# A two-layer hybrid decoder trunk: output projection in plain float32, three expert loads moved ahead of it

**Trace summary.** The page is one execution under the profiler, slowest core; times in us unless marked ns, Lnnn a source line. Parts: engine busy times, 40 slices in busy tenths (PEclk is TensorE's granted clock), DMA queues, the critical chain, the costliest instruction groups (busy, mean ns, idle before and its releaser), DMA issues.

```text
span 1229.1 us, 25332 instructions
## 1 busy us (share of the span) xinstructions
PE 1203.0 (98%) x10411; PEld 625.6 (51%) x10413; DVE 561.5 (46%) x1554; ACT 347.1 (28%) x717; POOL 127.6 (10%) x173
## 2 busy tenths in 40 slices
PE   9999999999999999999999999999999999999995
PEld 8886843344344343433398868344334443443341
DVE  5888653333333333333388877433333333333334
ACT  5667411111111111111275673111111111111111
POOL 2662200000000000000045431000000000000000
PEclk9999999999999999999999999999999999999999
DMA  9544899999999999999945529999999999999994
GB/s 362 198 175 182 331 408 427 426 426 426 426 427 424 429 426 426 425 427 426 377 168 196 221 106 409 406 427 426 426 428 426 425 427 425 427 426 426 425 428 188
DMA packets 43289, 454.90 MB, mean 370 GB/s; under 512 B 5296, under 2 KB 6064, under 8 KB 8880
## 3 DMA queue, kind: packets, MB, share of 16 engines
q1 hardware_dynamic: 42608, 452.29, 88.5%
q10 hardware_dynamic: 576, 1.05, 0.2%
HBM read 452.27 MB, written 1.05 MB: 369 GB/s over the span
## 4 chain that ended last, share of the span: by engine, by line
PE 79%; DVE 9%; DMA 7%; ACT 3%; issue 1%; POOL 1%; ACTq 0%; DVEq 0%; POOLq 0%
PE banks L1105 34%; PE banks L1132 17%; PE banks L1078 7%; DMA expert_weights<-in_moe_w 5%; PE banks L1143 5%; PE banks L1118 2%; PE banks L1022 1%; PE banks L969 1%; DVE prob L1783 1%; PE banks L1059 1%; PE banks L971 1%; PE banks L970 1%; ACT prob L1380 1%; ACT piece_hi L1307 1%; PE banks L671 1%
## 5 line engine op out<-in xcount | busy, mean ns | idle before, releaser
L1105 PE MATMUL banks<-expert_weights,gathered 128*64 128x512 f32 x1520 | 340.3, 595 | 1.7 <-DMA expert_weights<-in_moe_w 1.7
L1105 PEld LDWEIGHTS banks<-expert_weights,gathered 128*64 128x64 f32 x1520 | 105.2, 137 | 230.0 <-issue 230.0
L1132 PE MATMUL banks<-expert_weights,hT 128*32 128x512 f32 x1600 | 182.0, 595 | 2.3 <-DVE gathered L1972 2.3
L1987 DVE TENSOR_TENSOR sig<-sig,banks 128x256 f32<-128x256 f32 (+1 forms) x66 | 27.2, 413 | 340.9 <-ACT sig L1497 340.9
L1510 ACT ACTIVATE y_hi<-banks,gate_slot 128x512 fp32r<-128x512 f32 x126 | 86.6, 687 | 289.9 <-PE banks L1132 289.9
L1997 DVE SCALAR_TENSOR_TENSOR y_lo<-banks,gate_slot,y_hi 128x512 fp32r<-128x512 f32 x126 | 94.6, 751 | 160.6 <-ACT y_hi L1510 160.6
L1497 ACT ACTIVATE sig<-banks 128x256 f32<-128x256 f32 x64 | 24.6, 384 | 409.9 <-PE banks L1105 409.9
L1078 PEld LDWEIGHTS banks<-hot,x_part 128*128 128x128 bf16 x3072 | 93.3, 98 | 50.3 <-issue 50.3
L1132 PEld LDWEIGHTS banks<-expert_weights,hT 128*32 128x32 f32 x1600 | 47.6, 109 | 108.9 <-issue 108.1
L1078 PE MATMUL banks<-hot,x_part 128*128 128x64 bf16 x3072 | 100.7, 193 | 0.0
L1569 POOL TENSOR_TENSOR piece_lo<-pieces,piece_hi 128x256 fp32r<-128x256 f32 x112 | 90.7, 847 | 72.4 <-ACT piece_hi L1307 58.7
(11 more groups left out here) (262 smaller groups left out, 1527.3 us busy)
## 6 DMA issues: line engine op xcount, KB each, us to landing
expert_weights<-in_moe_w SPq DMA_DIRECT2D x132, 2048.0 KB, 24.2
expert_weights_in_ring<-in_moe_w SPq DMA_DIRECT2D x20, 2048.0 KB, 23.8
pieces<-in_pieces SPq DMA_DIRECT2D x32, 1024.0 KB, 5.8
expert_weights<-in_moe_w SPq DMA_DIRECT2D x26, 1024.0 KB, 9.5
expert_weights_in_rows<-in_moe_w SPq DMA_DIRECT2D x22, 1024.0 KB, 23.1
expert_weights_in_x<-in_moe_w SPq DMA_DIRECT2D x22, 1024.0 KB, 23.9
expert_weights_in_ring<-in_moe_w SPq DMA_DIRECT2D x8, 1024.0 KB, 9.7
shared_weights<-in_ws SPq DMA_DIRECT2D x2, 3072.0 KB, 12.2
```

Source lines behind the costliest of these rows:

```text
L1105: mm = pe.matmul(C[e * PAIR:(e + 1) * PAIR, :], xgT[:, d, e * PAIR:(e + 1) * PAIR], w[e][:, part], start=(d == 0), stop=(d == KD - 1))
L1132: mm = pe.matmul((A, B)[c][to:to + SLOTS, :], hT[:, f, of_:of_ + SLOTS], W[QUARTERS + c][e][:, f * 512:(f + 1) * 512], start=(f == 0), sto ...
```

**Old kernel.**

| | us |
|---|---|
| three runs, median (lowest to highest) | 1230.74 (1230.63 to 1232.79) |
| profiled execution, its span | 1229.1 |
| TensorE (PE) busy | 1203.0 (98%) |
| VectorE (DVE) busy | 561.5 (46%) |
| ScalarE (ACT) busy | 347.1 (28%) |
| GpSimd (POOL) busy | 127.6 (10%) |
| mean DMA rate | 370 GB/s |

**Task.**

```python
def _token_mixer(x, w_in, ..., w_out):
    p = _split_columns(x @ w_in)                      # 1024 -> all heads' columns
    o = jnp.concatenate([o_fox, o_nsa, o_dsa], -1)    # 16 heads x 64 = 1024
    return o @ w_out                                  # the output projection

for l in range(DEPTH):                                # DEPTH = 2
    mix = _token_mixer(x, w_in[l], ...)
    x = _layer_norm(ALPHA * x + mix, ln1_g[l], ln1_b[l])
    ffn = _moe(x, ...)                                # 64 experts, 1024 -> 2 x 256 -> 1024
    x = _layer_norm(ALPHA * x + ffn, ln2_g[l], ln2_b[l])
```

**Change tried.** The four pieces of the output projection and the heads are no longer split: one float32 matmul of 128x512 takes the place of the three, and it reads the piece and `xT` themselves. The splitting work goes away: four casts on ScalarE, the halves on VectorE (three pieces), one piece on GpSimd, and the heads' parts. The slots of the parts are therefore free once the input projection is over, and the loads 4, 5 and 6 of the experts are issued there, ahead of the attention's end; the two first quarters stay behind the output projection.

```diff
-LO_VECTOR = (1, 2, 3, 6, 14, 15, 16)
+LO_VECTOR = (1, 2, 3, 6)
...
                     sp.wait_ge(*at(proj, 2 * N_IN_PIECES))
                     load_half(3, 0)
+                    for k in (4, 5, 6):
+                        load(k)
...
                     sp.wait_ge(*at(mix, 2 * TT - 1))
-                    load_first_quarter(0)
-                    load(4)
+                    for e in range(2):
+                        load_first_quarter(e)
                     sp.wait_ge(*at(mix, 2 * TT))
-                    load_first_quarter(1)
                     load_half(3, 1)
-                    load(5)
-                    load(6)
...
                     def out_product(t, c, ks):
...
                         for k in ks:
-                            pe.matmul(out_, x_hi[:, k, cols], hi[:, :, k, :], start=(k == 0), stop=False, skip_group_check=True)
-                            pe.matmul(out_, x_hi[:, k, cols], lo[:, :, k, :], start=False, stop=False, skip_group_check=True)
-                            mm = pe.matmul(out_, x_lo[:, k, cols], hi[:, :, k, :], start=False, stop=(k == KD - 1), skip_group_check=True)
+                            mm = pe.matmul(out_, xT[:, k, cols], both[:, :, k, :], start=(k == 0), stop=(k == KD - 1), skip_group_check=True)
...
-                        pe.wait_ge(*at(heads_split, k + 1))
+                        pe.wait_ge(*at(o_sb, k + 1))
...
-                    split_hi(SPLIT_OUT[0])
...
-                    split_hi(SPLIT_OUT[1])
...
-                    split_hi(SPLIT_OUT[2])
...
-                    split_last_hi(0)
...
-                            split_last_hi(1)
...
-                        own.link(G.tensor_copy(x_hi[:, o, :], xT[:, o, :]))
-                        G.tensor_tensor(x_lo[:, o, :], xT[:, o, :], x_hi[:, o, :].bitcast(F32), ALU.subtract).then_inc(heads_split, 1)
...
-                    split_lo(14)
...
-                        if 5 <= u < 9:
-                            split_out(2 + (u - 5) // 2, (u - 5) % 2)
```

More of the change, by code:

```diff
@@ L33 @@
 SPLIT_IN = [n for n, (what, c) in enumerate(STREAM) if what == "in" and c >= 1]
-SPLIT_OUT = [n for n, (what, c) in enumerate(STREAM) if what == "out"]
-SPLIT = SPLIT_IN + SPLIT_OUT
+OUT_AT = [n for n, (what, c) in enumerate(STREAM) if what == "out"]
+SPLIT = SPLIT_IN
 HI_RING = 4
 LAST_IN_SLOT = STREAM.index(("in", 10)) % RING
-assert LAST_IN_SLOT not in [n % RING for n in SPLIT_OUT]
-LO_VECTOR = (1, 2, 3, 6, 14, 15, 16)
+assert LAST_IN_SLOT not in [n % RING for n in OUT_AT]
+LO_VECTOR = (1, 2, 3, 6)
 LO_POOL = [n for n in SPLIT if n not in LO_VECTOR]
@@ L357, in build @@
         hi_ready, lo_dve, lo_pool = sem("piece_hi_ready", 1 + len(SPLIT)), sem("piece_lo_by_vector", len(LO_VECTOR)), sem("piece_lo_by_gpsimd", len(LO_POOL))
-        heads_split = sem("heads_split", KD)
         def landed(k, c):
@@ L394, in hi_free, with pair_of @@
                 eng.wait_ge(*at(proj, 2 * c + 2))
-        def lo_pair(n):
+        def pair_of(n, slots):
             a, b = sorted((PLACE_IN_RING[n % RING], PLACE_IN_RING[(n + 1) % RING]))
             assert a == PLACE_IN_RING[n % RING]
-            return lo_ring[:, a:b + 1:b - a]
+            return slots[:, a:b + 1:b - a]
         def flat_piece(t):
             return t[:, :, :].rearrange("p k c -> p (k c)")
-        def hi_slot(n):
-            return (SPLIT.index(n) - SPLIT.index(SPLIT_OUT[0])) % HI_RING
         def hi_of(n):
-            return hi_ring[:, hi_slot(n)]
+            return hi_ring[:, SPLIT.index(n) % HI_RING]
         def score_bank(u):
@@ L964, in out_product @@
                         cols = slice(t * P, (t + 1) * P)
-                        first = SPLIT_OUT[2 * c]
-                        hi, lo = hi_ring[:, hi_slot(first):hi_slot(first) + 2], lo_pair(first)
                         out_ = mixed_out(t, c).rearrange("p (n c) -> p n c", n=2)
+                        both = pair_of(OUT_AT[2 * c], ring)
                         for k in ks:
-                            pe.matmul(out_, x_hi[:, k, cols], hi[:, :, k, :], start=(k == 0), stop=False, skip_group_check=True)
-                            pe.matmul(out_, x_hi[:, k, cols], lo[:, :, k, :], start=False, stop=False, skip_group_check=True)
-                            mm = pe.matmul(out_, x_lo[:, k, cols], hi[:, :, k, :], start=False, stop=(k == KD - 1), skip_group_check=True)
+                            mm = pe.matmul(out_, xT[:, k, cols], both[:, :, k, :], start=(k == 0), stop=(k == KD - 1), skip_group_check=True)
                         return mm
                     def out_early(c, k):
-                        pe.wait_ge(*at(heads_split, k + 1))
+                        pe.wait_ge(*at(o_sb, k + 1))
                         if k == 0:
-                            for n in (2 * c, 2 * c + 1):
-                                parts_ready(pe, SPLIT_OUT[n])
+                            for n in OUT_AT[2 * c:2 * c + 2]:
+                                pe.wait_ge(*at(piece_ld[n % RING], piece_count(n)))
                         return out_product(0, c, (k,))
@@ L1307, in split_hi @@
                             act.copy(flat_piece(hi_of(n))[:, cols], flat_piece(piece[n % RING])[:, cols]).then_inc(hi_ready, 1)
[L1309 to L1316, removed]
                     def columns_out(g):
@@ L1440, in _ @@
                         heads_out(v - 1)
-                        if v == 6:
-                            split_last_hi(1)
                     heads_out(len(TURNS) - 1)
@@ L1574, in _ @@
                     for n in LO_POOL:
-                        if n == LO_POOL[-2]:
+                        if n == LO_POOL[-1]:
                             pool.wait_ge(*at(p_ready, 2))
@@ L1834, in cmp_norm @@
                         V.tensor_tensor(rows_, rows_, pcs[:, 2, :].unsqueeze(2).broadcast_to([P, TT * heads, NC]), ALU.mult).then_inc(pc_ready, 1)
[L1836 to L1840, removed]
                     normalise(2)
@@ L1850, in _ @@
                         normalise(u)
-                        if 5 <= u < 9:
-                            split_out(2 + (u - 5) // 2, (u - 5) % 2)
-                        if u in (6, 8):
-                            own.settle()
-                            dve.nop().then_inc(lo_dve, 1)
                         if u == 4:
@@ L1859, in _ @@
                             maxima(u + 2)
[L1860 to L1864, removed]
                     def add_sublayer(t, c, sublayer):
```

**After the run.** Change in run time: +0.46%.

| | before | after |
|---|---|---|
| median (lowest to highest), us | 1231.13 (1230.63 to 1232.79) | 1235.76 (1235.53 to 1237.7) |
| ratio, 95% interval | | 1.0046 (1.0034 to 1.0057) |
| span of the profiled execution, us | 1229.1 | 1234.2 |

The kernel became 4.6 us slower. A second set of runs on another chip gave 1235.72 us against 1230.9 us, ratio 1.0044 (1.003 to 1.0057).

What follows compares the result with a forecast made beforehand. TensorE was taken to bound the kernel nearly everywhere: 1230.7 + 9.6 (mixing, both layers) - 2.8 (weights) = 1237.5 us, put at 1236.8 because ten products may fill gaps; range 1230.5 to 1240.5 us.

Steps and rivals of the forecast that it cites:

- The products: Output projection: each float32 product costs TensorE 0.19 us more, 6.1 us per layer: 4.2 behind the last turn, 1.9 between turns.
- The splitting: Attention's chain: dropping some 20 us of work per layer on VectorE, ScalarE and GpSimd wins 1.3 us per layer.
- the prediction's bound of 1.8 us: Attention windows: TensorE's idle time, 0.73 + 1.02 us, is the most that dropping the splitting can win per layer.
- The weights: Ends of the expert stages: early loads of 6 MB remove TensorE's waits for weights, 1.7 + 1.1 = 2.8 us in all.
- The way to the other side: Attention: busy time hides idle time; each mixing shortens by 5 us, early products vanish, kernel ends at 1230 us, no slower.

**Why the kernel became slower, and where the prediction was right and wrong.**

**The main cause.** A float32 product of 128x512 costs TensorE 0.863 us, the three fp32r matmuls cost 0.688 us, and there are 64 of them in the kernel. With the float32 products alone, the splitting and the loads left as before, the kernel took 1240.55 us against 1230.0 us: 10.6 us slower (95% interval 8.5 to 12.7). The rest of the change, most of all the dropped splitting, gives back a little more than half of that. The forecast (1236.8 us, slower) was right in direction and nearly in size, 5.7 to 6.1 us against the 4.6 us measured. The nearness is in part luck: the prediction had the turns of attention end 0.6 us later per layer (1.9 us for the products less 1.3 us for the splitting), and they took about 1 us less than before, while it credited the early loads with 2.8 us that they did not bring. The two errors cancel in part.

The times of the single steps don't add up closer than 1 to 2 us: the changed kernel with the loads put back was 7.4 us slower than the kernel before on one chip and 5.8 us on the other. The lengths of stages from the traces, given below, are the finer measure.

**The products, forecast +12.2 us, measured +10.6 us.** The mechanism was right. The 22 products behind the last turn, which the prediction put at 4.2 us more per layer, measured 3.9 us. The price of a float32 product was taken from the experts' matmuls, which are 64 wide with two side by side (7.03 us for 16, so 0.88 us for a full width); a full-width matmul came a little cheaper. From 0.175 us more for each of 64 products 11.2 us would follow; between the turns of attention, where the prediction put 1.9 us per layer, some of it went into gaps: 0.7 and 0.9 us in the two layers while the splitting is there, 1.5 us without it. These lengths run from the rounding of the last input piece that waits for its load to the end of the turns. The Trainium skill ("FP8 and Floating Point Precision", section "TensorE Precision Notes") says that true FP32 takes four passes through the array. By that rule an estimate for 512 columns at the granted 2.4 GHz is 4 x 512 / 2.4 = 853 ns; the trace, 863 ns, agrees. The three fp32r matmuls take 0.227 us each in the trace.

**The splitting, forecast -2.6 us, measured -3.2 us (-3.7 us by the lengths of the turns).** I took at most 1.8 us per layer to be winnable, from TensorE's busy time in the windows of the attention (34.27 of 35 and 23.98 of 25 us), and took 1.3 us. As a bound on what the splitting cost, that was wrong: with the splitting dropped and the three matmuls kept, the turns ended 2.7 and 2.6 us earlier in the two layers and the kernel took 1224.45 us against 1230.0 us, 5.6 us less. From the rounding of that input piece on, the turns are 2.7 and 2.4 us shorter, while TensorE's idle time in the two windows fell only from 1.75 to 0.36 us. Busy time of TensorE hides waits. An fp32r matmul of 512 columns is drawn 0.39 us long, but the next one starts after 0.227 us when nothing holds it, so by an estimate from these two numbers up to 0.16 us of waiting behind each group doesn't count as idle. The Trainium skill ("Perfetto Trace Analysis", section "Tensor Engine Instruction (MATMUL, LD_WEIGHTS)") says that the profiler estimates TensorE's end times rather than observing them; the trace agrees, with 0.39 us drawn where the next matmul starts after 0.227 us. Only part of the 5.6 us came through in the change: with the float32 products dropping the splitting gave 3.2 us (1240.55 to 1237.35 us), by the length of the turns 1.9 and 1.8 us in the two layers. That lies close to the prediction's bound of 1.8 us, but the bound gave another reason for it, and the waits hidden in busy time show that this reason doesn't hold. What the lengths show is that the two effects compete for one slack: the ten larger products fill part of the time that the splitting had held, and cost 0.8 and 0.6 us more in the two layers once it is gone. The times point the same way, though their intervals are wide: 10.6 - 5.6 us would be +5.0 us, while both together, with the loads in the old place, measured +7.4 us (1237.35 against 1230.0 us).

**The weights, forecast -2.8 us, measured between nothing and -1 us.** I took TensorE's waits for weights, 1.7 + 1.1 us, as what early loads would remove, since they move 6 MB, 15 us of transfers, into idle time. None of the 1.7 us went away: after the change TensorE still waited 0.90 and 0.85 us for the last load of each layer. The 1.1 us in the ring's room did go, and 0.8 and 0.5 us of it came back in two profiles with the loads put back; but with the float32 products alone, loads in their old place, that wait was absent too, so it isn't shown that the early loads removed it. With the loads put back, the kernel took 1236.74 us against 1235.72 us, a difference that its intervals don't separate from nothing. A head start of transfers counts only as far as the rooms can take it. Early loads leave the DMA half idle (share 0.47 after, 1.01 before) until the first room is used, and from then to the last wait for weights it took 435.1 to 436.6 us in the changed kernel, the kernel before and the kernel with the loads put back. The step that failed was to take the waits as a shortfall that a head start cures; what the traces show is the end of a stream of nearly fixed length that starts when the first room has been used.

**The way to the other side** was that the attention hid more idle time than the profile shows, so that 5 us per layer come back and the kernel ends at 1230 us. The first half of it holds, with 2.4 to 2.7 us in place of 5. But the early products did not vanish in what was freed: without the splitting they cost 1.5 of the 1.75 us that ten of them add.

**What stays open.** The expert stages of the two layers, from the end of the output projection to the last wait for weights, took 911.9 us together before and 910.3 us after. The kernel with only the float32 products took 910.5 us without any early load, and the changed kernel with the loads put back took 912.1 and 911.3 us in two profiles. So the 1.6 us can't be put down to the early loads, and what they hang on wasn't tried. Nor is it known why in layer 1 the last input piece that waits for its load is rounded 0.6 to 1.0 us later in the kernels with float32 products (59.0 to 59.2 us after the mark) than in the two with three matmuls (58.4 and 58.2 us).

**What to carry to other kernels.**

Three fp32r matmuls on split operands beat one float32 matmul as long as the splitting hides behind TensorE: compare 3 x 0.227 us with 0.86 us for 512 columns first, and ask next what the splitting itself costs in the chain, here 2.4 to 2.7 us per layer with the three matmuls. Read TensorE's slack from the starts of its matmuls against their unhindered spacing, not from its busy share. Loads issued earlier into a ring that is full anyway move the idle time behind them: they help only if the consumer frees rooms earlier too.

**What the runs showed of the hardware.**

The expert loads that ran through the attention at 429 GB/s (95 to 120 us, against 173 GB/s before) did not slow it: with the loads put back its end moved by 0.1 us in layer 0, and from the last input piece that waits for its load the turns took 68.15 to 68.17 us without the early loads and 68.15 to 68.51 us with them. And a product in float32 of full width (0.863 us for 128x512) came 2% cheaper than the same width put together from two matmuls of 64 columns side by side (0.88 us).
